# First attention on whole q and k, two heads on the halves of the array, outputs with queries on rows; modulation sums in the projection

## The chip, the core and the metric

One core of one Trainium2 chip runs the whole program. The metric is the device time of one execution in microseconds (us). Five engines run their own instruction streams and meet by semaphores: TensorE (PE; its weight loads are listed as PEld), VectorE (DVE), ScalarE (ACT), GpSimd (POOL) and SyncE (SP), which issues most of the DMAs.

## The reference

Three blocks on a sequence of 2048 rows of 1024: a first block of dilated window attention beside a convolution, a second block with its own attention, a Fourier mixer and a modulation vector, and a mixture of experts. What the change touches is the attention of the first block, the modulation vector of the second, and the start of the experts. Of the first:

```python
z = jnp.einsum('bsd,de->bse', rmsnorm(x, norm_pre_g), w_in)
q, k, v, g_attn, c_h, c_b, c_c, g_conv = jnp.split(z, cuts, axis=-1)
q, k = rope(q, pos), rope(k, pos)             # 12 heads of 64
for window, dilation in ((128, 1), (512, 4), (2048, 16)):
    # positions regrouped by residue mod dilation, blocks of 128 queries;
    # query i sees keys i-128..i of its residue: the own block and the one before
    s = einsum(q_block, keys) * 64 ** -0.5;  masked by the band
    m = max(s);  p = exp(s - m);  den = sum(p);  lse = m + log(den)
    o = (p / den) @ values
attn = sum over the patterns of softmax(lse) * o, times silu(g_attn)
```

The modulation vector is silu(c) @ w_ada + b_ada, with w_ada of 1024 x 6144.

## The kernel before

The program is a row of stages that follow each other; at the end of a stage every engine waits for all of its signals: the projection (Project, 0 to 818.4 us), the first attention (Attend, to 1505.7), the mixing of its outputs, the second block, and the experts (Experts, from about 2760 to the end). Matrices that need more than one reduced-precision product are kept in two parts, hi and lo (the remainder), with products hi x hi, lo x hi and hi x lo (L172 to L174); an f32 operand without such parts is multiplied in one plain f32 matmul.

**Project** walks over column chunks of w_in: for each half of the sequence three chunks of q and k, then the convolution's chunks, then the chunks of v and the gates. For q and k, VectorE and GpSimd apply the rope, TensorE turns the result, ScalarE makes the hi part (act_qk) and VectorE the lo part (dve_qk, L577), and SP stores both into s_qkT in HBM. SP also brings the x tiles (sp_x), the weight pieces (sp_piece, L679) and stores the convolution (sp_conv), in program order. TensorE turns the tokens' rows into hT (pe_to_hT) while it multiplies.

**Attend** works on six pairs of heads. A pair has 48 units of 128 queries: 16 in each of the three patterns. A unit has two key blocks (15 + 12 of the units of a pair) or, for the first block of a residue, one (1 + 4 + 16); `lo` marks which. The steps of a unit are spread over eight iterations, one order on every engine. TensorE's order in iteration i is: the turn of unit i-7's output into rows (pe_rows, L976), the value product of unit i-5 (pe_value, L969; v as the weights, the two heads in the two column halves), the transposes of the probabilities of unit i-3 (pe_turn, L955), and the scores of unit i (pe_score, L943 with q's hi part and L944 with its lo part, for each head, k on all 128 rows with q zero or doubled where it doesn't belong). For d = 4 and 16 the operands of the scores are read with a stride of d. VectorE masks the scores and takes their maximum (L1037), copies outputs (L1050, L1055) and every fifth copy of turned probabilities (L1045). ScalarE makes the exponentials (L994) and the other four copies (L1007). SP stores one row tile per unit (s_o, 288 stores from 16 buffers), which the maximum of 16 units later waits for. GpSimd issues the loads of q and k (5 MB a pair, twice buffered), and SP those of the values.

**Modulation** runs inside Attend, one chunk of 128 columns in every sixth iteration, 48 in all: SP loads 512 KB of w_ada into one of two buffers (sp_load), GpSimd multiplies it by silu(c) (L760) and adds in three more steps (L766 twice, L769), TensorE sums over partitions with a column of ones (L774, between a unit's scores and the next row turn), VectorE adds the bias (L779) and SP stores.

**Experts** begins with a binary search for thresholds on VectorE (dve_search, rounds from L2696), then slots and picks of tokens for the first two experts, and gathers. Weights come in pieces of 1 MB through three raw buffers; ScalarE makes the hi part (L2645) and VectorE the lo part (L2793). The lo parts of the first five pieces are made by GpSimd, which has them as the first of its work in the stage (L2817); the sixth and later ones come to VectorE among the products.

Of the kernel before, what the change touches and what calls it, by code (L numbers as in the profile page):

```python
# [16 lines left out]
P = 128  # L17
# [159 lines left out]
class Core:  # L177


    def __init__(self, nc, ctx, io):  # L180
# [4 lines left out]
        self.s_qkT = dram("s_qkT", 2, 2 * NHP, P, S)  # L185
# [48 lines left out]
class Project:  # L234
# [8 lines left out]
    def __init__(self, core):  # L243
# [17 lines left out]
        self.qkT = [Split(sb(f"qkT_hi{i}", [P, 4, P], F32R), sb(f"qkT_lo{i}", [P, 4, P], F32R)) for i in range(2)]  # L261
        self.vg = [sb(f"vg{i}", [P, BANK]) for i in range(2)]
        self.cc = sb("cc", [P, BANK])
        self.u = sb("u", [P, NC, BANK + 2])
        self.acc = sb("acc", [P, BANK])
        self.sg = sb("sg", [P, BANK])
        self.co = sb("co", [P, BANK])
        self.xT_banks, self.z_banks, self.qk_banks = core.banks[0:2], core.banks[2:6], core.banks[6:8]

# [36 lines left out]

        self.w_in = [s.dma(f"w_raw{i}_in", brought[i]) for i in range(4)]
# [10 lines left out]
        self.qk_hi, self.qk_lo = s.take("qk_hi", nr), s.take("qk_lo", nr)  # L318
        self.qk_st = [s.dma(f"qk{i}_stored", nr) for i in range(2)]
# [35 lines left out]
    def pe(self, w):  # L355
        self.pe_to_hT(w, 0)
        self.pe_to_hT(w, 1)
        for n, t, step, kind, c, follow in self.walk():
            if kind == "conv":
                if step % self.GT == 0:  # L360
                    self.pe_conv(w, n, t, step)
            else:
                self.pe_tokens(w, n, t, step)
                if c < 3 and step:
                    self.pe_qk(w, self.rot_at[n, step] - 1)
            if follow is not None:
                self.pe_to_hT(w, follow)
            if c < 3 and kind == "tokens" and step == self.HT - 1:
                self.pe_qk(w, self.rot_at[n, step])

    def pe_to_hT(self, w, t):
        w.wait_ge(self.core.eye_in, 1)
        w.wait_ge(self.xn_out, t + 1)
        for h in range(2):
# [40 lines left out]
    def pe_qk(self, w, r):  # L415
        bank = self.qk_banks[r % 2]
        w.wait_ge(self.qk_lo, r - 1)
# [7 lines left out]
    def act(self, w):  # L425
# [14 lines left out]
        self.act_norm(w, 2)  # L440
        for n, t, step, kind, c, follow in self.walk():
            if kind == "conv":
                if step % self.GT == 0:
                    self.act_conv(w, self.z_at[n, step], self.conv_at[n, step])
# [44 lines left out]
    def act_qk(self, w, r, c):  # L489
        out, bank = self.qkT[r % 2], self.qk_banks[r % 2]  # L490
        bv = bank[:, :].rearrange("p (k t) -> p k t", k=4)
        w.wait_ge(self.qk_turned, r + 1)
        w.wait_ge(self.qk_st[r % 2], r // 2 * 2)
        for k0, k1, scale in self.qk_scales(c):
            end = w.e.activation(out.hi[:, k0:k1, :], bv[:, k0:k1, :], ACT.Copy, scale=scale)
        end.then_inc(self.qk_hi.h, 1)

    def qk_scales(self, c):
        nq = min(max(NHP - 4 * c, 0), 4)
        return [r for r in ((0, nq, -(HD ** -0.5)), (nq, 4, 1.0)) if r[0] < r[1]]  # L500

# [9 lines left out]
    def act_conv(self, w, z, i):  # L511
        w.wait_ge(self.z_out, z + 1)
        w.wait_ge(self.conv_dve, 7 * (i - 1) + 1)
# [7 lines left out]
    def dve(self, w):  # L521
        w.e.memset(self.u[:, :, 0:2], 0.0).then_inc(self.u_clear.h, 1)
        w.wait_ge(self.small_in, 6)
# [5 lines left out]
        for n, t, step, kind, c, follow in self.walk():  # L529
            if kind == "conv":  # L530
                if step % self.GT == 0:
                    self.dve_conv(w, self.z_at[n, step], self.conv_at[n, step], c)
            elif c < 3:
                self.dve_rotate(w, self.z_at[n, step], self.rot_at[n, step], t)
                if step:
                    self.dve_qk(w, self.rot_at[n, step] - 1, c)
# [4 lines left out]
            if kind == "tokens" and c < 3 and step == self.HT - 1:  # L541
                self.dve_qk(w, self.rot_at[n, step], c)
# [29 lines left out]
    def dve_qk(self, w, r, c):  # L572
        out, bank = self.qkT[r % 2], self.qk_banks[r % 2]
        bv = bank[:, :].rearrange("p (k t) -> p k t", k=4)
        w.wait_ge(self.qk_hi, r + 1)
        for k0, k1, scale in self.qk_scales(c):
            end = w.e.scalar_tensor_tensor(out.lo[:, k0:k1, :], bv[:, k0:k1, :], scale,  # L577
                                           out.hi[:, k0:k1, :].bitcast(F32), ALU.mult, ALU.subtract)
        end.then_inc(self.qk_lo.h, 1)

    def dve_conv(self, w, z, i, j):
# [3 lines left out]
        w.wait_ge(self.z_out, z + 2)  # L585
        w.wait_ge(self.conv_act, 2 * i + 1)
# [19 lines left out]
    def pool(self, w):  # L606
# [34 lines left out]
    def sp(self, w):  # L641
# [8 lines left out]
        self.sp_x(w, 4)  # L650
        for n, t, step, kind, c, follow in self.walk():
# [12 lines left out]
            if kind == "tokens" and c < 3 and step == self.HT - 1:  # L664
                self.sp_qk(w, self.rot_at[n, step], c, t)

# [18 lines left out]
    def sp_qk(self, w, r, c, t):  # L685
        w.wait_ge(self.qk_lo, r + 1)
        for half, tile in enumerate((self.qkT[r % 2].hi, self.qkT[r % 2].lo)):
            w.e.dma_start(self.core.s_qkT[half, 4 * c:4 * c + 4, :, t * P:(t + 1) * P].rearrange("k p t -> p k t"),
                          tile[:, :, :].bitcast(F32)).then_inc(self.qk_st[r % 2].h, 16)
# [13 lines left out]
class Modulation:  # L703
# [6 lines left out]
    def __init__(self, core, sb, banks):  # L710
        self.core, self.banks = core, banks
# [4 lines left out]
        self.part = sb("ada_part", [P, ADA_CHUNK])  # L716
# [38 lines left out]
    def pool_chunk(self, w, n):  # L755
# [3 lines left out]
        w.wait_ge(self.summed, n)  # L759
# [9 lines left out]
        w.e.tensor_tensor(self.part[:, :], wb[:, 0, :], wb[:, 1, :], ALU.add).then_inc(done.h, 1)  # L769

    def pe_sum(self, w, n, bank):
        w.wait_ge(self.one_set, 1)
        w.wait_ge(self.added, (1 + self.SUMS) * (n + 1))
        w.e.matmul(bank[0:1, 0:ADA_CHUNK], self.ones[:, 0:1], self.part[:, :], start=True, stop=True).then_inc(self.summed.h, 1)  # L774
# [53 lines left out]
class Attend:  # L828


    NROWS = 16

    def __init__(self, core, wide):
# [4 lines left out]
        self.slots = []  # L838
        for i in range(2):
            self.slots.append(dict(  # L840
                q_hi=[sb(f"at_qhi{i}{h}", [P, S], F32R) for h in range(2)],
                q_lo=[sb(f"at_qlo{i}{h}", [P, S], F32R) for h in range(2)],
                k=[sb(f"at_k{i}{h}", [P, S], F32R) for h in range(2)]))
# [4 lines left out]
        self.oT = [sb(f"oT{i}", [P, P]) for i in range(3)]  # L848
        self.rows = [sb(f"rows{i}", [P, ROW]) for i in range(self.NROWS)]
        banks = core.banks  # L850
        self.s_banks, self.t_banks, self.o_banks, self.b_banks = banks[0:2], banks[2:4], banks[4:6], banks[6:8]
        self.mod = Modulation(core, sb, self.b_banks)
# [11 lines left out]
        for u in range(N):  # L864
            by = "dve" if u % 5 == 0 else "act"
# [3 lines left out]
        self.b_use, self.b_free = {}, []  # L869
        for i in range(self.steps()):  # L870
            if 0 <= i - 7 < N:
                self.b_use["row", i - 7] = len(self.b_free)
                self.b_free.append(("row", i - 7 + 1))
            if (c := self.mod_chunk(i)) is not None:
                self.b_use["mod", c] = len(self.b_free)
                self.b_free.append(("mod", c + 1))

        self.wide_in = wide.signals("wide_out", D)
        self.band_in, self.cleared = s.dma("band_in", 1), s.take("cleared", 4)
        self.qk_in = [[s.dma(f"qk{i}_{part}_in", self.qk_loads(i, part), pool=True) for part in range(2)] for i in range(2)]  # L880
# [4 lines left out]
        self.valued, self.oT_out = s.take("valued", N), s.take("oT_out", N)  # L885
        self.o_turned, self.row_out = s.take("o_turned", N), s.take("row_out", N)
        self.row_st = [s.dma(f"row{i}_stored", -(-(N - i) // self.NROWS)) for i in range(self.NROWS)]

    def qk_loads(self, slot, part):

        n = sum(1 for hp in range(NHP) if hp % 2 == slot)
        return 7 * n if part == 0 else 7 if slot == 0 else 0

    def steps(self):
        return len(self.units) + 7

# [2062 lines left out]
```

## Time and profile before

| | us |
| --- | --- |
| three runs | 4009.58, 4014.72, 4016.21 (median 4014.72) |
| the profiled execution | 4005.56 |
| its span, first to last instruction | 4003.8 |
| TensorE busy in the span | 3514.3 (88%) |
| VectorE, ScalarE, GpSimd busy | 1861.8 (47%), 1358.0 (34%), 1007.5 (25%) |

Engines' busy times overlap, so they don't add up to the span. A row of the trace's timeline gives the start of an instruction, its length, its engine and line, output <- input, and xN where N records stand together; [n <-X] says that the engine was idle for n us before it until X. TensorE's instructions are pipelined: each one's length includes its way through the array, so a sequence is priced by the distance of the starts. In the windows PEclk is the granted TensorE clock as a part of 2.4 GHz.

### The profile page before, as it was taken

To read this page: it belongs to the slowest core of one execution; us is meant where nothing else is said; L and a number is where in the kernel's file an instruction comes from. 1 tells how busy PE (TensorE), PEld (TensorE's weight loads), DVE (VectorE), ACT (ScalarE), POOL (GpSimd) and SP (SyncE) were. 2 spreads that over 40 slices of the span, in tenths; PEclk is the share of its full clock that TensorE was granted. 3 is DMA by queue.
4 is the path that set the end of the run, shared out by engine and by line. 5 is a ranking of instruction groups with operands and counts; after the bars stand their busy time and mean duration, and the time that the engine had idled before them with its cause. 6 is when DMAs were issued, how large, how long until landed. Compare 5 with 4: busy or idle time off the path is not lost. (4 is left out here: it accounts for less than half of the span.)

```text
span 4003.8 us, 56440 instructions
## 1 busy us (share of the span) xinstructions
PE 3514.3 (88%) x21711; PEld 2951.7 (74%) x21711; DVE 1861.8 (47%) x4393; ACT 1358.0 (34%) x2957; POOL 1007.5 (25%) x1112
## 2 busy tenths in 40 slices
PE   6999999958799996869977598994599999999998
PEld 4788778846677774759954265873599999999997
DVE  3421342034455567852211198224656555555553
ACT  4112311135456562124410155122133333333342
POOL 3100310023333333324410142344112122121221
PEclk9999999979899998989988699996799999999999
DMA  5422441176566636623251454224166666666663
GB/s 162 125 66 92 121 126 61 66 147 173 137 152 158 158 84 242 205 93 93 83 168 20 76 90 83 95 100 139 68 208 213 207 210 211 209 212 207 214 204 112
DMA packets 514530, 559.78 MB, mean 140 GB/s; under 512 B 55252, under 2 KB 437044, under 8 KB 510294
## 3 DMA queue, kind: packets, MB, share of 16 engines
q1 hardware_dynamic: 447782, 475.07, 38.0%
q0 software_dynamic: 60352, 79.78, 10.0%
q8 instruction: 173, 2.83, 0.3%
q10 hardware_dynamic: 6128, 1.32, 0.2%
q14 instruction: 95, 0.78, 0.1%
HBM read 436.90 MB, written 119.10 MB: 139 GB/s over the span
## 5 line engine op out<-in xcount | busy, mean ns | idle before, releaser
L994 ACT ACTIVATE probs<-scores,rows 128x256 f32<-128x256 f32 (+1 forms) x576 | 261.3, 454 | 246.3 <-DVE rows L1037 245.5
L1037 DVE CUSTOM_DVE_ANT_0 scores<-bank,band 128x256 f32<-128x256 f32 (+1 forms) x576 | 187.7, 364 | 297.8 <-PE bank L944 214.4
L172 PE MATMUL bank<-w_hi,hT_hi 128*128 128x512 f32 x768 | 309.0, 402 | 0.9 <-POOL hT_lo L631 0.9
L943 PE MATMUL bank<-at_k,at_qhi 128*128 128x256 f32 (+1 forms) x576 | 233.2, 412 | 82.2 <-DVE rows L1037 47.6
L173 PE MATMUL bank<-w_lo,hT_hi 128*128 128x512 f32 x768 | 304.8, 397 | 0.0
L174 PE MATMUL bank<-w_hi,hT_lo 128*128 128x512 f32 x768 | 304.7, 397 | 0.0
L943 PEld LDWEIGHTS bank<-at_k,at_qhi 128*128 128x128 f32 x576 | 158.4, 275 | 84.4 <-DVE rows L1037 49.3
L2628 ACT ACTIVATE e_sil<-bank 128x256 f32<-128x256 f32 x128 | 49.1, 383 | 489.7 <-PE bank L174 489.6
L944 PE MATMUL bank<-at_k,at_qlo 128*128 128x256 f32 (+1 forms) x576 | 207.9, 368 | 0.0
L760 POOL TENSOR_TENSOR w_ada<-w_ada,c_act 128x1024 f32<-128x1024 f32 x48 | 90.9, 1895 | 420.6 <-DMA b_ada<-in_b_ada 237.9
L2670 DVE TENSOR_TENSOR e_hid<-e_sil,bank 128x256 f32<-128x256 f32 x128 | 53.4, 417 | 270.2 <-ACT e_sil L2628 270.2
L955 PE MATMUL bank<-eye,probs 128*128 128x128 f32 x900 | 167.9, 300 | 10.5 <-ACT probs L994 10.5
L174 PEld LDWEIGHTS bank<-w_hi,hT_lo 128*128 128x128 f32 x768 | 145.4, 189 | 34.5
L558 DVE TENSOR_TENSOR w_lo<-w_raw,w_hi 128x1024 fp32r<-128x1024 f32 x64 | 87.8, 1386 | 178.4 <-ACT w_hi L483 175.9
L172 PEld LDWEIGHTS bank<-w_hi,hT_hi 128*128 128x128 f32 x768 | 145.7, 190 | 33.3 <-issue 1.1
L2848 POOL DMA_INDIRECT out<-e_y,idx x32 | 51.3, 1603 | 472.6 <-DVE e_y L2808 467.7
L173 PEld LDWEIGHTS bank<-w_lo,hT_hi 128*128 128x128 f32 x768 | 145.5, 189 | 32.2
L969 PE MATMUL bank<-probsT,at_v 128*64 128x128 f32 x1800 | 168.5, 297 | 0.0
L944 PEld LDWEIGHTS bank<-at_k,at_qlo 128*128 128x128 f32 x576 | 161.8, 281 | 0.0
L2826 POOL CAST e_hh<-e_hid 128x256 fp32r<-128x256 f32 x128 | 53.6, 418 | 419.5 <-DVE e_hid L2670 419.5
L955 PEld LDWEIGHTS bank<-eye,probs 128*128 128x128 f32 x900 | 97.5, 145 | 61.8 <-issue 50.4
L969 PEld LDWEIGHTS bank<-probsT,at_v 128*64 128x64 f32 x1800 | 96.9, 140 | 47.7 <-issue 27.3
(356 smaller groups left out, 10805.5 us busy)
## 6 DMA issues: line engine op xcount, KB each, us to landing
e_raw<-in_w_gate SPq DMA_DIRECT2D x64, 1024.0 KB, 5.2
e_raw<-in_w_up SPq DMA_DIRECT2D x64, 1024.0 KB, 5.7
e_raw<-in_w_down SPq DMA_DIRECT2D x64, 1024.0 KB, 5.3
w_raw<-in_w_in SPq DMA_DIRECT2D x48, 512.0 KB, 3.8
w_ada<-in_w_ada SPq DMA_DIRECT2D x48, 512.0 KB
s_o<-rows SPq DMA_DIRECT2D x288, 66.0 KB, 3.6
o_in<-s_o SPq DMA_DIRECT2D x48, 396.0 KB, 4.3
s_qkT<-qkT_hi SPq DMA_DIRECT2D x48, 256.0 KB, 2.3
```

The costliest lines, as they stand in the source:

```text
L172: pe.matmul(out, left.hi, right.hi, start=start, stop=False)
L173: pe.matmul(out, left.hi, right.lo, start=False, stop=False)
L174: return pe.matmul(out, left.lo, right.hi, start=False, stop=stop)
L558: w.e.tensor_tensor(to.lo, self.raws[m % 4][:, :, :], to.hi.bitcast(F32), ALU.subtract).then_inc(self.w_lo.h, 1)
L760: w.e.tensor_tensor(wb[:, :, :], wb[:, :, :], self.ca[:, :].unsqueeze(2).broadcast_to([P, ND, ADA_CHUNK]), ALU.mult).then_inc(done.h, 1)
L943: w.e.matmul(out, s["q_hi"][h][:, qs], s["k"][h][:, ks], start=True, stop=False)
L944: end = w.e.matmul(out, s["q_lo"][h][:, qs], s["k"][h][:, ks], start=False, stop=True)
L955: end = w.e.transpose(bank[:, (2 * h + kb) * P:(2 * h + kb + 1) * P], pr[:, h, kb * P:(kb + 1) * P], self.core.eye[:, :])
L969: end = w.e.matmul(bank[h * HD:(h + 1) * HD, 0:P], v[:, blk, h * HD:(h + 1) * HD], pT[:, h, kb, :], start=kb == kb0, stop=kb == 1)
L994: end = w.e.activation(pr[:, h, lo:], sc[:, h, lo:], ACT.Exp, bias=row[:, P + h:P + h + 1], scale=-1.0, accum_out=row[:, P + 2 + h:P + 3 + h])
L1037: end = w.e.tensor_tensor_reduce(sc[:, h, lo:], bank[:, h * 2 * P + lo:(h + 1) * 2 * P], self.band[:, lo:], 1.0, 3e38, ALU.add, ALU.min, r ...
L2826: w.e.tensor_copy(self.h.hi[:, fh, :], self.hid[i % 2][:, :]).then_inc(self.h_hi.h, 1)
```

## The change

1. Project stores q and k whole, as f32, in one copy (s_qkT without the hi/lo axis): the lo part of VectorE (dve_qk) is gone.
2. In Attend the scores of a head are one plain f32 matmul over 64 rows, head 0 on rows 0 to 63 and head 1 on rows 64 to 127, each into its own PSUM bank. GpSimd loads 2 MB of q and k per pair and, for d = 4 and 16, copies q and k by residue within SBUF (4 copies of 128x2048 a pair), so that the score's operands lie contiguous.
3. The value product takes the turned probabilities as weights and moves v's 64 columns, so that queries come out on rows: the oT copies and the row turns are gone, and VectorE copies the rows straight from the output's bank. Every third copy of turned probabilities is VectorE's.
4. The modulation's chunks are moved from Attend to Project, at every second step of most chunks from the second one on; TensorE sums a chunk at the next such place. Its partial sum is double buffered, c and the first chunks are requested behind the x tile 4, ScalarE waits for c before its walk, and the convolution's buffers are shared with the rope's (added waits on rope_out, conv_dve and conv_st).
5. In Experts the lo parts of the first five pieces are VectorE's: two behind the first pick, three behind the turn of the first tokens.

```diff
         self.act_norm(w, 2)                       # ACT, ahead of Project's walk
+        self.mod.act_begin(w)
...
         self.sp_x(w, 4)                           # SP, ahead of Project's walk
+        self.mod.sp_begin(w)
...
-    def dve_qk(self, w, r, c):
...
+            if (c := self.mod_at.get((n, step))) is not None:      # POOL, in Project's walk
+                self.mod.pool_chunk(w, c)
...
+            if (c := self.sum_at.get((n, step))) is not None:      # PE, in Project's walk
+                w.wait_ge(self.h_out, NT if n < len(self.chunks) else 2 * NT)
+                w.wait_ge(self.mod.row_out, c - 1)
+                self.mod.pe_sum(w, c, self.xT_banks[c % 2])
...
+            if (c := self.sum_at.get((n, step))) is not None:      # SP; the next load stands behind it
+                self.mod.sp_store(w, c)
...
         for h in range(2):                        # Attend.pe_score
-            out = bank[:, h * 2 * P + lo:(h + 1) * 2 * P]
-            w.e.matmul(out, s["q_hi"][h][:, qs], s["k"][h][:, ks], start=True, stop=False)
-            end = w.e.matmul(out, s["q_lo"][h][:, qs], s["k"][h][:, ks], start=False, stop=True)
+            own = slice(h * HD, (h + 1) * HD)
+            end = w.e.matmul(banks[h][:, lo:2 * P], q[own, at:at + P], k[own, at - P + lo:at + P], start=True, stop=True)
...
-                end = w.e.matmul(bank[h * HD:(h + 1) * HD, 0:P], v[:, blk, h * HD:(h + 1) * HD], pT[:, h, kb, :],
-                                 start=kb == kb0, stop=kb == 1)
+                end = w.e.matmul(bank[:, own], pT[:, h, kb, :], v[:, blk, own], start=kb == kb0, stop=kb == 1)
...
-    def pe_rows(self, w, u):
-        bank = self.pe_b_bank(w, self.b_use["row", u])
-        w.wait_ge(self.oT_out, u + 1)
-        w.e.transpose(bank[:, 0:P], self.oT[u % 3][:, :], self.core.eye[:, :]).then_inc(self.o_turned.h, 1)
...
+    def pool_residues(self, w, hp, n):
+        d = PATTERNS[n][1]
...
+        for to, tile in zip(self.dilated[n], self.plain[hp % 2]):
+            w.e.tensor_copy(to[:, :].rearrange("p (r j) -> p r j", r=d),
+                            tile[:, :].rearrange("p (j r) -> p r j", r=d)).then_inc(self.by_residue.h, 1)
...
-        for x in range(2):                        # Experts.dve
-            self.dve_mark(w, x)
-            self.dve_pick(w, x)
+        self.dve_mark(w, 0)
+        self.dve_pick(w, 0)
+        for m in range(self.FIRST):               # FIRST = 2
+            self.dve_piece(w, m)
+        self.dve_mark(w, 1)
+        self.dve_pick(w, 1)
+        self.dve_turn(w, 0)
+        for m in range(self.FIRST, self.EARLY):   # EARLY = 5
+            self.dve_piece(w, m)
```

## Rows read from the trace of the kernel before

**Rows 1.** Windows: us, busy PE, PEld, DVE, ACT, POOL, PEclk, DMA, GB/s.
```profile
818.40:869.90 51.50, 6.38 (x30) 5.62 (x28) 10.25 (x22) 5.67 (x18) 13.13 (x17) 0.54 1.01 168
869.90:1505.70 635.80, 575.72 (x4211) 455.23 (x4210) 348.02 (x1816) 373.34 (x1368) 227.84 (x225) 0.93 0.59 144
```

**Rows 2.** Waits in Attend: total us, times, longest.
```profile
DVE scores L1037 <- DMA s_o<-rows: 70.6, 7, 18.7
```

**Rows 3.** Timeline of TensorE, one full unit of the first pattern.
```profile
872.63 0.37 PE L943 MATMUL bank<-at_k,at_qhi 128*128 128x256 f32 x1
...
873.39 0.66 PE L969 MATMUL bank<-probsT,at_v 128*64 128x128 f32 x8
873.99 0.66 PE L955 MATMUL bank<-eye,probs 128*128 128x128 f32 x4
874.40 0.37 PE L943 MATMUL bank<-at_k,at_qhi 128*128 128x256 f32 x1
```

**Rows 4.** Timeline of TensorE, d = 4, with a modulation sum and without.
```profile
1124.79 0.42 PE L944 MATMUL bank<-at_k,at_qlo 128*128 128x256 f32 x1
...
1125.44 0.33 PE L976 MATMUL bank<-eye,oT 128*128 128x128 f32 x1
...
1127.58 0.42 PE L944 MATMUL bank<-at_k,at_qlo 128*128 128x256 f32 x1
1127.82 0.29 PE L976 MATMUL bank<-eye,oT 128*128 128x128 f32 x1
```

**Rows 5.** Timeline of TensorE, second attention: 64-row scores, then transposes.
```profile
2446.01 0.45 PE L2063 MATMUL bank<-w_k,w_qlo 64*128 64x384 f32 x2
2446.39 0.88 PE L2076 MATMUL bank<-eye,w_p 128*128 128x128 f32 x6
```

**Rows 6.** Timeline of TensorE, the router's product.
```profile
2737.65 1.96 PE L2300 MATMUL bank<-w_router,r_hT 128*128 128x16 f32 x16 [0.80 <-ACT r_hT L2328]
```

**Rows 7.** Timeline of GpSimd, the first modulation chunk.
```profile
866.13 1.90 POOL L760 TENSOR_TENSOR w_ada<-w_ada,c_act 128x1024 f32<-128x1024 f32 x1 [34.33 <-DMA b_ada<-in_b_ada]
...
870.27 0.46 POOL L769 TENSOR_TENSOR ada_part<-w_ada 128x128 f32<-128x128 f32 x1
```

**Rows 8.** DMA issues: count, KB each, us to landing; Attend's start, then the page's.
```profile
at_qhi<-s_qkT POOLq DMA_DIRECT2D x4, 512.0 KB, 9.6
...
at_v<-s_v SPq DMA_DIRECT2D x1, 1024.0 KB, 10.8
...
c<-in_c SPq DMA_DIRECT2D x1, 4.0 KB, 10.6
...
e_raw<-in_w_gate SPq DMA_DIRECT2D x64, 1024.0 KB, 5.2
```

**Rows 9.** Timelines of the projection, several engines.
```profile
40.43 0.64 ACT L476 ACTIVATE hT_hi<-h 128x512 fp32r<-128x512 f32 x1 [2.77 <-DVE h L550]
...
112.73 1.29 POOL L637 TENSOR_TENSOR turned<-rotA,rotB 128x512 f32<-128x512 f32 x1 [4.28 <-DVE rotB L568]
...
295.11 0.37 SPq L679 DMA_DIRECT2D w_raw<-in_w_in  x1
297.87 0.60 ACT L508 ACTIVATE vg<-bank 128x512 f32<-128x512 f32 x1 [4.04 <-PE bank L174]
```

**Rows 10.** Timeline of Experts: search rounds, the first pick's end, the first tokens.
```profile
2766.10 0.21 DVE L2696 TENSOR_TENSOR cand<-thr,bits 128x48 int32<-128x48 int32 x1
2769.47 0.21 DVE L2696 TENSOR_TENSOR cand<-thr,bits 128x48 int32<-128x48 int32 x1
2795.97 0.21 DVE L2696 TENSOR_TENSOR cand<-thr,bits 128x48 int32<-128x48 int32 x1
...
2848.02 0.16 DVE L2786 TENSOR_TENSOR weight<-lists 128x2 f32<-128x2 f32 x1
...
2856.65 0.60 ACT L2651 ACTIVATE e_xTh<-bank 128x512 fp32r<-128x512 f32 x1 [70.27 <-PE bank L2583]
```

**Rows 11.** Groups of lines in Experts: busy, mean ns, idle before.
```profile
L2793 DVE TENSOR_TENSOR e_w0l<-e_raw,e_w0h 128x2048 fp32r<-128x2048 f32 x38 | 87.0, 2289 | 41.2 <-ACT e_w0h L2645 40.9
```

More of the change, by code:

```diff
@@ L305, in __init__ @@
         nr, nv, nconv = len(self.rot_at), len(self.vg_at), len(self.conv_at)
+        places = [(n, step) for n in range(1, len(self.order)) if n != len(self.chunks) - 1 for step in range(0, self.HT, 2)]
+        self.mod_at = {places[c]: c for c in range(Modulation.N)}
+        self.sum_at = {places[c + 1]: c for c in range(Modulation.N)}
+        self.sums_before = sum(1 for n, _ in self.sum_at if n < len(self.chunks) - 1)
         self.w_in = [s.dma(f"w_raw{i}_in", brought[i]) for i in range(4)]
@@ L570, in dve_rotate, with dve_conv @@
                           ALU.mult).then_inc(self.rotated.h, 1)
-    def dve_qk(self, w, r, c):
[L573 to L581, printed above, removed]
+    def dve_conv(self, w, z, i, j, rotations):
         e, u, acc, done = w.e, self.u, self.acc, self.conv_dve
@@ L665, in sp @@
                 self.sp_qk(w, self.rot_at[n, step], c, t)
+            if (c := self.sum_at.get((n, step))) is not None:
+                self.mod.sp_store(w, c)
     def sp_x(self, w, t):
@@ L715, in __init__ @@
         self.wa = [sb(f"w_ada{i}", [P, ND, ADA_CHUNK]) for i in range(2)]
-        self.part = sb("ada_part", [P, ADA_CHUNK])
+        self.part = [sb(f"ada_part{i}", [P, ADA_CHUNK]) for i in range(2)]
         self.b = [sb(f"b_ada{i}", [1, ADA_CHUNK]) for i in range(2)]
@@ L837, in __init__ @@
         self.band = sb("band", [P, 2 * P])
[L838 to L843, printed above, removed]
+        pair = lambda name: (sb(name + "_q", [P, S]), sb(name + "_k", [P, S]))
+        self.plain = [pair(f"at{i}") for i in range(2)]
+        self.dilated = {n: pair(f"at_by{PATTERNS[n][1]}") for n in range(1, NP3)}
         self.values = [sb(f"at_v{i}", [P, NT, P]) for i in range(3)]
@@ L884, in __init__ @@
         self.copied = {by: s.take(f"probsT_{by}", counts[by]) for by in counts}
-        self.valued, self.oT_out = s.take("valued", N), s.take("oT_out", N)
-        self.o_turned, self.row_out = s.take("o_turned", N), s.take("row_out", N)
+        self.valued, self.row_out = s.take("valued", N), s.take("row_out", N)
         self.row_st = [s.dma(f"row{i}_stored", -(-(N - i) // self.NROWS)) for i in range(self.NROWS)]
-    def qk_loads(self, slot, part):
-        n = sum(1 for hp in range(NHP) if hp % 2 == slot)
-        return 7 * n if part == 0 else 7 if slot == 0 else 0
     def steps(self):
-        return len(self.units) + 7
-    def mod_chunk(self, i):
-        return i // 6 if i % 6 == 5 and i // 6 < Modulation.N else None
+        return len(self.units) + 6
     def lo(self, u):
@@ L1027, in dve @@
                 self.dve_max(w, i)
-            if (c := self.mod_chunk(i)) is not None:
-                self.mod.dve_row(w, c, self.b_banks[self.b_use["mod", c] % 2])
     def dve_max(self, w, u):
-        sc, bank, row, lo = self.scores[u % 2], self.s_banks[u % 2], self.rows[u % self.NROWS], self.lo(u)
+        sc, banks, row, lo = self.scores[u % 2], self.s_banks[u % 2], self.rows[u % self.NROWS], self.lo(u)
         w.wait_ge(self.scored, u + 1)
@@ L1059, in pool @@
-    def pool(self, w):
-        for step in range(14):
-            self.pool_load(w, 0, step)
-        later = []
-        for i in range(self.steps()):
-            if i % self.per == 10 and i // self.per + 1 < NHP:
-                later = [(i // self.per + 1, step) for step in range(7)]
-            if later and i % 3 == 0:
-                self.pool_load(w, *later.pop(0))
-            if (c := self.mod_chunk(i)) is not None:
-                self.mod.pool_chunk(w, c)
-    def pool_load(self, w, hp, step):
-        parts = 2 if hp == 0 else 1
-        part, step = divmod(step, 7)
-        s, done = self.slots[hp % 2], self.qk_in[hp % 2][part]
+        w.e.tensor_copy(self.rows[u % self.NROWS][:, 0:P], self.o_banks[u % 2][:, 0:P]).then_inc(self.row_out.h, 1)
```

202 lines of the change are left out of this document (85 added, 117 removed).

## The prediction, made before the changed kernel was run

> **What bounds the kernel now.** I read the windows by stage first, then the waits, then timelines of single steps. In the attention stage's main stretch, 869.9 to 1505.7 us, TensorE shows 575.7 of 635.8 us busy, VectorE 348.0, ScalarE 373.3, GpSimd 227.8 [rows 1]: TensorE sets the pace. The rest is mostly one wait: VectorE stands 70.6 us in seven stalls of up to 18.7 us until a row store has landed [rows 2], because 288 small stores share the transfer engines with 5 MB of q and k per head pair, the value loads and the modulation weights. The 51.5 us ahead of it are startup: 6.4 us of TensorE work, the transfer engines full throughout [rows 1].
>
> **Scores, values, turns (gain).** Inside a full unit of the first pattern one period is 1.77 us: score at 872.63, the row turn, eight value records 873.39, four turns 873.99, the next score 874.40 [rows 3]. The pieces priced:
>
> - Turns: four transposes of 128 columns in 0.41 us (873.99 to 874.40) [rows 3]; stays.
> - Scores: before, four matmuls over 256 keys on full rows, two reading q's remainder. After, one plain f32 matmul per head on 64 rows. A plain f32 matmul is two records: a full unit's four value matmuls stand as x8 [rows 3]. With a record of 128 columns at about 0.11, one of 256 takes 0.22 and a head 0.43. Two 64-row tiles side by side: the nearest row is the second attention's score, x2 with 64 rows and 384 columns in 0.45 us [rows 5], about what one alone would need. So I take 0.43 for both heads (bounds: 0.43 and 0.86; 0.21 and 0.43 for a unit with one key block).
> - Switching the array between 64 rows and 128 is a new cost. From that 64-row step to the transposes behind it 2446.01 to 2446.39 [rows 5] is 0.38 us, of which 0.17 us are 384 columns streaming: 0.21, and a first weight load of 0.06 unhidden: 0.25 out. Into the mode I take 0.15 (bounds for both together 0.05 and 0.55).
> - Values: before, eight records with the two heads in separate column halves, 873.39 to 873.99, 0.60 us [rows 3]. After, eight records on the full array, 64 columns each, with a new 128x128 f32 weight tile each. The nearest row is the router product, sixteen records of 16 columns over 128x128 f32 weights in 1.96 us [rows 6]: (1.96 - 0.27)/15 = 0.113 each, so the weight load sets the pace. 8 x 0.113 = 0.90, four for a one-block unit 0.45 (bounds: 0.053 a record if only columns counted, 0.165 if load and stream add).
> - The row turn is gone.
>
> A full unit becomes 0.90 + 0.41 + 0.15 + 0.43 + 0.25 = 2.14 us, a one-block unit 0.45 + 0.21 + 0.15 + 0.22 + 0.25 = 1.28. A head pair has 27 of the first and 21 of the second (15 + 12 and 1 + 4 + 16): 57.8 + 26.9 = 84.7, six pairs 508 us. A unit of the first pattern thus gets slower (1.77 to 2.14); what pays is the d=4 pattern, whose queries and keys lie strided today: from one unit's last score to the next unit's, 1124.79 to 1127.58, is 2.8 us, 2.4 without the sum between [rows 4], plus the stalls. Against 635.8 this is -128.
>
> ScalarE's 373 us fall to about 355 (one copy in three goes to VectorE instead of one in five) and VectorE loses the oT copies: both stay under 508, so TensorE remains the bound. GpSimd's four copies of 128x2048 per pair are not in the trace; its 128x1024 multiply takes 1.90 us [rows 7], so 3.8 each (bounds 2 and 10); they have some 15 units, about 30 us, each time, and hide. If each takes 15 us they show.
>
> **Row stores.** They go behind 2 MB of q and k per pair instead of 5 and no modulation weights. A 1 MB value load takes 10.8 us [rows 8]; sixteen row buffers of 2.1 us cover 34. I let the 70.6 us [rows 2] go; it is inside the -128. If they stay they come back up to +70.
>
> **Startup.** c and 1 MB of modulation weights stand ahead of values, and 14 loads of q and k ahead of both; GpSimd itself waits 34.3 us for the first chunk [rows 7]. After, three things remain in a row: the first halves of q and k (a 512 KB load took 9.6), the first values (10.8) [rows 8] and TensorE's 6.4 us of first scores and turns [rows 1]: 27 instead of 51.5, -24.5 (bounds -5 and -32).
>
> Attention together: -128 - 24.5 = -152.
>
> **Modulation in the projection (cost).** Three parts.
> First, 48 sums in TensorE's stream, which is full there. A step with a sum shows 1124.79 to 1125.44, 0.65 us from the last score to the row turn, one without 1127.58 to 1127.82, 0.24 [rows 4]: 0.41 x 48 = +20 (bounds 10 and 30).
> Second, on SP the next chunk's load is issued behind the convolution's store, which waits for VectorE's last step: today SP comes past it at 295.11 [rows 9]. Then 0.7 of issues, the load (9.6 us for 512 KB with the queues full, 5.2 for 1 MB in the experts [rows 8]; I take 6.7 with two smaller requests around it) and GpSimd's four steps, 866.13 to 870.73 = 4.6 [rows 7], end at 307. TensorE reaches the place of that sum at about 298, when today's first token bank is read (297.87, [rows 9]). Some 8.5 us, and the chunk order has two such places, after each half's convolutions: +17 (12 to 24). Behind the waiting sum stand all products of the projection.
> Third, ScalarE's new wait for c before its walk: the request is issued behind the fourth x tile, at about 38 us, and c landed in 10.6 us [rows 8], while ScalarE had its next work at 40.43 [rows 9]; behind it stand the first hT tiles, so about +10, less 3 for the q and k remainders that VectorE no longer makes: +7 (0 to 12).
> Behind GpSimd's chunk of 4.6 us stands its next rope, for which TensorE waits with its turn of q and k, one step of products later. Ahead of a rope GpSimd is idle for 4.28 us [rows 9], which holds all but 0.3 us of a chunk, and the step of products behind the rope covers that, so I put nothing on it; without this cover it is 0.3 x 48 = 14, and 1 us each, +48, if chunks on GpSimd run longer beside VectorE's own. Sum +44 (20 to 95).
>
> **Experts.** VectorE's search rounds normally take 3.37 us (2766.10 to 2769.47); the next two, while GpSimd makes the early weight remainders, take 26.5 (to 2795.97) [rows 10]: 26.5 - 6.7 = 19.8 us, on the chain. The remainders now go to VectorE behind the picks. Back come two of 2.29 us [rows 11]; only the second one frees the raw buffer for the fifth piece, whose load takes 5.2 us [rows 8] and whose hi part on ScalarE, of the same size, I put at the same 2.3: ScalarE can take the first turned tokens 4.6 + 5.2 + 2.3 = 12.1 us after the first pick (2848.02) instead of the 8.6 seen (2856.65) [rows 10]. -19.8 + 3.5 = -16 (bounds -20 and 0).
>
> **Sum.** The profiled execution took 4005.6 us. 4005.6 - 152 + 44 - 16 = 3881; the runs' median of 4014.7 stands 9 us above it: 3890.
>
> **Where the Trainium skill speaks against it.** The row is the 0.21 us gap behind 64-row tiles [rows 5]. The Trainium skill, "TensorEngine Tiling (Array Packing)", section "Key Properties", says that the array is drained when the tiling changes, so the mode isn't to be switched often; the trace agrees, with that gap. This kernel switches twice in each of 288 units; 0.4 x 288 = 115 us are in my sum for it, and without the drain the sum would come to about 3775. The other: the value records of [rows 3] follow each other at 0.075 and the turns at 0.10, each with a weight load. The Trainium skill, "TensorE: Matmul & The Clock Gate", section "What overlaps and what doesn't", lets a weight load go beside a matmul only in another row group; load and stream would then add to 0.165 a record and the sum would come to about 3985. The turns at 0.10 with full-array loads disagree, so I give it little.
>
> **Rivals.**
> 1. The heads' scores do not run side by side, so the change does only half of what it says: +0.43 and +0.21 a unit, (27 x 0.43 + 21 x 0.21) x 6 = +97, 3985. For: no pair of 64-row tiles runs in this stage today; against: [rows 5]. 0.15, together with value records in which load and stream add.
> 2. The value's weight loads hide and only 64 columns count: -0.06 x 8 x 162 - 0.06 x 4 x 126 = -108; then ScalarE's 355 us come near, and the time is 3785 to 3800. 0.12.
> 3. The row stores still stall: +40 to +70, 3930 to 3960. For: stores keep their number, 288, and every store is many small packets; against: 3 MB less per pair. 0.13.
> 4. Slower: TensorE falls to its lower clock level in attention and stays there. The granted clock is 0.54 in the startup, where TensorE waits, and 0.93 behind it [rows 1]; the changed stage has a gap behind each of 576 switches, which the stage of before has not. At 1.2 instead of 2.4 GHz the 508 us become about 1010, and the time 4385. It decides from 126 of the 506 extra us, a quarter of the stage at the lower level. Against: nothing but TensorE itself paces the stage. 0.07.
>
> **Chances and range.** My forecast 0.53, the rivals 0.15, 0.12, 0.13 and 0.07. Its own range is 3850 to 3935, from the bounds of the drains, startup and the projection. For 8 times in 10 I go from 3800 (part of rival 2) to 3990 (rivals 1 and 3). A measurement here can tell about 0.2%, 8 us. Faster 0.92 (all cases but the fourth rival, less 0.01), within 0.02, slower 0.06 (the fourth rival, less 0.01).
>
> **What would show it.** Right: the attention's main stretch at 480 to 540 us with TensorE over 90% busy; the score pair of a unit in about 0.45 us and x8 value records in 0.9; the wait of VectorE for row stores gone; startup under 30 us; the projection 20 to 60 us longer, with two TensorE waits for a GpSimd chunk of some 8 us each behind the convolutions; all search rounds at 3.4 us. Wrong: score records one behind the other, value records of 0.05 or 0.17 us, ScalarE or VectorE as the releaser of most TensorE idle time, TensorE waiting on GpSimd's residue copies, or the granted clock at 0.5 in the stage.

## The result and the profile after

The changed kernel takes 4279.0 us (median of four runs, 4275.4 to 4280.9) against 4014.3: ratio 1.0668, 95% interval 1.0653 to 1.0683, slower. The forecast was 3890, with 3800 to 3990 as its range.

By stage, from the traces: the projection ends at 863.2 us instead of 818.4 (+44.8, forecast +44); the attention takes 926.3 instead of 687.3 (+239.0, forecast -152); the experts, from the end of the stage before to the last instruction, 1233.2 instead of 1246.2 (-13, forecast -16). So two of three terms came as forecast, and the third missed by 391 us. The page shows where (TensorE's busy tenths and the granted clock in 40 slices of 107 us):

```profile
PE   6999999989999999788798759899489999999998
PEclk9999999955555555599898878999689999999999
```

From 855 to 1818 us the clock stands at 0.5, with TensorE busy for seven to nine tenths and more of each slice. The windows (columns as in [rows 1]) of one stall in the projection and of the attention:

```profile
306.00:313.00 7.00, 0.54 (x3) 0.11 (x2) 0.00 (x0) 0.60 (x1) 4.46 (x5) 0.78 0.62 197
313.00:315.00 2.00, 1.98 (x6) 1.28 (x7) 0.28 (x1) 0.00 (x0) 1.92 (x2) 0.50 0.00 0
315.00:317.00 2.00, 2.00 (x7) 1.57 (x6) 0.00 (x0) 0.00 (x0) 1.84 (x3) 0.56 0.81 226
317.00:319.00 2.00, 2.00 (x10) 1.63 (x9) 0.00 (x0) 0.00 (x0) 1.19 (x2) 1.00 0.13 37
...
863.20:886.40 23.20, 6.82 (x26) 3.48 (x26) 3.95 (x21) 6.87 (x22) 12.60 (x9) 0.57 0.84 274
886.40:1789.50 903.10, 902.46 (x3826) 677.89 (x3826) 300.15 (x1515) 377.89 (x1323) 84.61 (x30) 0.50 0.19 55
```

Read them against each other. Behind a wait of some 6.5 us the projection's products run at 1.2 GHz (0.50) and are at 2.4 again four microseconds later. In the attention TensorE waits in the startup, the clock falls in the same way, and then 903 us of work, 99.9% busy, do not bring it back. Before, the level was 0.50 in that startup too, and 1.00 as soon as the steady units ran. The 0.93 of [rows 1] is not that one rise alone: in six waits in the middle of the stretch, between 907 and 1354 us, the level fell in the kernel before, and each time its units had it back after 10 to 21 us. Its windows around one such wait, of 6.1 us (columns as above):

```profile
1139.00:1145.00 6.00, 1.06 (x4) 1.02 (x4) 1.89 (x8) 1.08 (x4) 2.10 (x2) 0.52 0.67 117
1145.00:1156.00 11.00, 8.72 (x46) 6.32 (x45) 4.79 (x25) 5.31 (x19) 8.11 (x10) 0.50 1.00 224
1156.00:1166.00 10.00, 10.00 (x69) 8.10 (x68) 5.06 (x26) 6.03 (x22) 0.00 (x0) 0.98 0.88 162
```

TensorE's timeline of one unit of the first pattern, after:

```profile
1040.00 1.23 PE L931 MATMUL bank<-at_k,at_q 64*128 64x256 f32 x4
1041.15 1.97 PE L957 MATMUL bank<-at_v,probsT 128*128 128x64 f32 x8
1042.91 1.06 PE L942 MATMUL bank<-eye,probs 128*128 128x128 f32 x4
1043.90 1.23 PE L931 MATMUL bank<-at_k,at_q 64*128 64x256 f32 x4
```

A period is 3.90 us, where [rows 3] had 1.77 and the forecast 2.14. The waits of TensorE in the projection (engine, output, line, what it waited for; us in total, times, longest):

```profile
PE bank L790 <- POOL ada_part L785: 13.1, 2, 6.6
```

These are the two waits behind the convolutions. The start of the experts, VectorE and ScalarE, answering [rows 10]:

```profile
3086.32 0.21 DVE L2656 TENSOR_TENSOR cand<-thr,bits 128x48 int32<-128x48 int32 x1
3089.69 0.21 DVE L2656 TENSOR_TENSOR cand<-thr,bits 128x48 int32<-128x48 int32 x1
...
3114.74 0.16 DVE L2746 TENSOR_TENSOR weight<-lists 128x2 f32<-128x2 f32 x1
...
3129.81 2.04 ACT L2606 ACTIVATE e_xTh<-bank 128x512 fp32r<-128x512 f32 x4
```

Every search round now takes 3.37 us, and the first tokens are taken 15.1 us behind the first pick, not 8.6 as before.

### The profile page after: what moved, and what is told of

It is laid out like the page before. It is cut to its first block and busy times, and to the rows that moved or that the text cites. A ratio compares the mean times of both kernels' runs of the same rounds, so it can differ in the third digit from the quotient of the medians.

```text
span 4277.2 us, 55400 instructions
## 1 busy us (share of the span) xinstructions
PE 3880.8 (91%) x21423; PEld 3187.6 (75%) x21423; DVE 1795.5 (42%) x4080; ACT 1363.9 (32%) x2919; POOL 1068.1 (25%) x1096
## 5 line engine op out<-in xcount | busy, mean ns | idle before, releaser
L957 PEld LDWEIGHTS bank<-at_v,probsT 128*128 128x128 f32 x1800 | 405.0, 326 | 135.9 <-issue 135.3
L957 PE MATMUL bank<-at_v,probsT 128*128 128x64 f32 x1800 | 458.3, 429 | 4.5 <-DMA at_v<-s_v 4.5
L942 PE MATMUL bank<-eye,probs 128*128 128x128 f32 x900 | 251.9, 421 | 1.0 <-ACT probs L975 1.0
L942 PEld LDWEIGHTS bank<-eye,probs 128*128 128x128 f32 x900 | 196.5, 262 | 2.4 <-ACT probs L975 1.8
L931 PE MATMUL bank<-at_by_k,at_by_q 64*128 64x128 f32 (+1 forms) x768 | 184.2, 578 | 0.0
L1057 POOL COPY at_by_q<-at_q 128x2048 f32<-128x2048 f32 x12 | 45.3, 3774 | 493.9 <-PE bank L931 486.7
L776 POOL TENSOR_TENSOR w_ada<-w_ada,c_act 128x1024 f32<-128x1024 f32 x48 | 102.7, 2140 | 200.1 <-DMA b_ada<-in_b_ada 200.1
L931 PEld LDWEIGHTS bank<-at_by_k,at_by_q 64*128 64x128 f32 x768 | 97.1, 310 | 63.5 <-issue 63.5
L988 ACT ACTIVATE probsT<-bank 128x512 f32<-128x512 f32 (+1 forms) x192 | 96.5, 503 | 102.4 <-PE bank L942 100.6
```

Source lines behind the costliest of these rows:

```text
L776: w.e.tensor_tensor(wb[:, :, :], wb[:, :, :], self.ca[:, :].unsqueeze(2).broadcast_to([P, ND, ADA_CHUNK]), ALU.mult).then_inc(done.h, 1)
L931: end = w.e.matmul(banks[h][:, lo:2 * P], q[own, at:at + P], k[own, at - P + lo:at + P], start=True, stop=True)
L942: end = w.e.transpose(bank[:, (2 * h + kb) * P:(2 * h + kb + 1) * P], pr[:, h, kb * P:(kb + 1) * P], self.core.eye[:, :])
L957: end = w.e.matmul(bank[:, own], pT[:, h, kb, :], v[:, blk, own], start=kb == kb0, stop=kb == 1)
L988: w.e.activation(to, src, ACT.Copy).then_inc(self.copied["act"].h, 1)
```

## The experiments

Two theories at first. START: the clock falls because TensorE waits in the startup, and the stage would hold the high level if it found it. MIX: the work of a unit pulls the clock down wherever it starts. The first four kernels each add or put back one piece of work, in one run beside the kernel before (4018.0 on that chip). All kernels but the last three ran once each; what decides between the theories is 250 us and more, and the four runs of the changed kernel lie within 5.4 us.

**Products in the startup.**

```diff
+        self.pe_idle(w, 110)                 # eye x eye into a bank not yet used
         for i in range(self.steps()):
...
                 self.pe_score(w, i)
+                if i < 5:
+                    self.pe_idle(w, 6)
```

> The changed kernel with 140 products of the identity with itself during the attention's startup (110 before the first score, 6 after each of the first five), into a bank that nobody uses yet; the rest is unchanged. Theory START: the clock falls because TensorE waits in the startup, and at the high level it would hold; then the granted clock stays at 1.00, a full unit of the first pattern takes 1.95 us instead of 3.90, the stretch of 903 us about 455, the time about 3830 us. Theory MIX: the work of a unit itself keeps the level low; then the clock falls to 0.50 within some microseconds of the first steady units, the period is 3.9 us again and the time is 4270 to 4290.

Measured: 3886.5 us. The window of the steady stretch, from the first value product (at 902.0; in the changed kernel at 886.4) to its end, and a unit in it:

```profile
902.00:1397.00 495.00, 494.24 (x3828) 378.93 (x3826) 296.51 (x1515) 357.90 (x1326) 80.14 (x28) 1.00 0.34 98
```

```profile
919.79 0.70 PE L938 MATMUL bank<-at_k,at_q 64*128 64x256 f32 x4
920.42 1.11 PE L964 MATMUL bank<-at_v,probsT 128*128 128x64 f32 x8
921.36 0.61 PE L949 MATMUL bank<-eye,probs 128*128 128x128 f32 x4
921.90 0.70 PE L938 MATMUL bank<-at_k,at_q 64*128 64x256 f32 x4
```

The clock is 1.00 from end to end, in the changed kernel's own units. START holds, MIX in this form falls: at the high level the mix keeps it. The unit takes 2.11 us, not the 1.95 that I had from halving 3.90: the low level stretches a unit by 1.85, not by 2. The products themselves lengthen the startup, from 23 to some 41 us.

**Values over 128 columns.**

```diff
-                end = w.e.matmul(bank[:, own], pT[:, h, kb, :], v[:, blk, own], start=kb == kb0, stop=kb == 1)
+                end = w.e.matmul(bank[:, h * P:(h + 1) * P], pT[:, h, kb, :], v[:, blk, :], start=kb == kb0, stop=kb == 1)
```

> The changed kernel with the value product of each head over all 128 columns of the pair's values (both heads' columns, the other head's half of the result is not read) instead of 64; scores and turns unchanged. If it is the new value product (records paced by their weight loads) that keeps the clock low: the granted clock goes to 1.00, a value record still takes about 0.11 us, a unit 1.95 to 2.1, the time 3830 to 3880. If the 64-row scores keep it low: clock 0.50, value records 0.22 us as now, a unit 3.9, time 4280; if wide records cost their columns on top, 4.4 us a unit and 4390.

**Scores over all rows.**

```diff
-            own = slice(h * HD, (h + 1) * HD)
-            end = w.e.matmul(banks[h][:, lo:2 * P], q[own, at:at + P], k[own, at - P + lo:at + P], start=True, stop=True)
+            end = w.e.matmul(banks[h][:, lo:2 * P], q[:, at:at + P], k[:, at - P + lo:at + P], start=True, stop=True)
```

> The changed kernel with each head's scores over all 128 rows of q and k (it adds both heads' products, so the scores are not the reference's); no 64-row tile and no switch of tile shape is left in the stage; values unchanged. If the 64-row tiles or the switches keep the clock low: granted clock 1.00, a full unit about 0.90 + 0.41 + 0.86 = 2.2 us, the stage's stretch about 520 us, the time about 3900. If the value product does: clock 0.50, a full unit about 4.4 us, the time 4380 to 4420.

**The value product of before.**

```diff
-                end = w.e.matmul(bank[:, own], pT[:, h, kb, :], v[:, blk, own], start=kb == kb0, stop=kb == 1)
+                end = w.e.matmul(bank[own, 0:P], v[:, blk, own], pT[:, h, kb, :], start=kb == kb0, stop=kb == 1)
...
+        w.e.transpose(self.s_banks[i % 2][0][:, 2 * P:3 * P], self.oT[u % 3][:, :], self.core.eye[:, :]).then_inc(self.o_turned.h, 1)
```

> The changed kernel with the value product of before (values as weights, the two heads in the two column halves, then a copy and a turn into rows by TensorE); 64-row scores, residues and the rest as changed. If the new value product keeps the clock low: granted clock about 1.00, a full unit 0.60 + 0.41 + 0.2 + 0.6 = 1.8 to 1.95 us, the time 3790 to 3850. If the 64-row scores and switches do: clock 0.50, 3.6 to 3.9 us a unit, the time 4210 to 4290.

Measured: 3891.2, 3855.3 and 3849.4 us. In all three TensorE waits in the startup as in the changed kernel, and the clock is low as the steady units begin; windows from there on, in this order:

```profile
890.00:895.00 5.00, 5.00 (x21) 4.02 (x22) 0.98 (x5) 1.55 (x5) 5.00 (x2) 0.50 0.98 266
895.00:1400.00 505.00, 504.56 (x3807) 389.92 (x3806) 295.54 (x1510) 356.08 (x1320) 81.64 (x29) 1.00 0.33 96
```

```profile
885.00:890.00 5.00, 5.00 (x22) 4.62 (x21) 1.14 (x6) 1.69 (x5) 4.37 (x2) 0.55 0.94 236
890.00:1366.00 476.00, 475.23 (x3802) 458.46 (x3800) 295.29 (x1510) 348.83 (x1318) 80.80 (x28) 1.00 0.35 102
```

```profile
885.00:890.00 5.00, 5.00 (x24) 3.17 (x24) 1.84 (x7) 1.69 (x5) 5.00 (x2) 0.50 1.18 282
890.00:1364.00 474.00, 469.50 (x4090) 302.96 (x4086) 344.59 (x1797) 344.72 (x1318) 81.36 (x29) 1.00 0.35 102
```

I had set the value product against the scores, as if one of them were the cause. Each of the three edits alone (the last brings its row turn with it) brings the clock back within a few microseconds: it takes the narrow value product and the 64-row scores together, beside the turns that all of these kernels have, to leave it low. The switches between tile shapes are not the cause by themselves: the last kernel keeps all 576 and recovers. As a part of the cause they are not excluded, since no kernel here has 64-row scores without them. The last kernel also has the faster unit, 1.92 us (918.24 to 920.16 on its timeline) instead of 2.11: its value records take 0.60 and the row turn 0.20, the new value records 0.94. The first two times missed their forecasts, 3891 above 3830 to 3880 and 3855 below 3900; the level came out as the first case of each said.

So the theory became TWO LEVELS: the changed kernel's units keep whichever level they find. Three kernels test that in the middle of the stage (before on that chip: 4015.0).

**A burst ahead of unit 24**, the startup left as it is.

```diff
+        if u == 24:
+            for _ in range(40):
+                w.e.matmul(banks[0][:, 2 * P:3 * P], self.core.eye[:, :], self.core.eye[:, :], start=True, stop=True)
```

> The changed kernel, its startup unchanged (so the clock is at 0.50 as the stage begins), with 40 products of the identity with itself ahead of the scores of unit 24. Theory TWO LEVELS (the units of the changed stage hold whichever level they find: they don't raise the clock from 0.50 and don't let it fall from 1.00): clock 0.50 up to unit 24, 1.00 from the burst to the end of the stage; some 830 us at half the level become 415, the time is 3860 to 3890. Theory WAIT ONLY (what counts is how the stage began, a burst in the middle does nothing lasting): the clock falls back to 0.50 behind the burst, the time is 4280 to 4300.

Measured: 3909.6 us; above the range, since the remaining units gain a factor of 1.8 and not 2.

```profile
900.00:960.00 60.00, 60.00 (x253) 46.12 (x252) 19.30 (x86) 22.60 (x74) 1.05 (x2) 0.50 0.22 71
960.00:970.00 10.00, 10.00 (x86) 9.76 (x86) 0.61 (x5) 0.07 (x1) 0.00 (x0) 0.95 0.01 2
970.00:1424.00 454.00, 453.37 (x3514) 347.11 (x3512) 273.46 (x1409) 330.91 (x1234) 79.19 (x26) 1.00 0.33 97
```

**A wait ahead of unit 101**, in the first kernel of this section (products in the startup) and in the one with the value product of before.

```diff
+            if i == 101:                         # PE; POOL makes three copies behind the scores of unit 100
+                w.wait_ge(self.gap, 3)
```

> The kernel with the products of the identity in the startup (3886 us, clock 1.00 throughout the stage), with one wait of TensorE added ahead of unit 101: for three copies of 128x2048 on GpSimd, some 11 us. Theory TWO LEVELS: the clock falls in the wait and stays at 0.50 for the remaining 187 units of the stage: those take about 330 us more, the time is 4200 to 4240. If the clock comes back by itself within the stage: 3898 to 3915.

> The kernel with the value product of before (3849 us) and the same added wait of some 11 us ahead of unit 101. If it is the combination of the new value product and 64-row scores that doesn't raise the clock, this one comes back to 1.00 within some 5 us behind the wait as it did behind its startup: 3860 to 3870. If any stage with 64-row scores stays low after a wait in its middle: 4150 to 4200.

Measured: 4163.3 and 3863.1 us. The copies are contiguous and took 1.9 us each, so that the wait was 6.0 and 5.9 us instead of 11. The time of 4163.3 lies below its range: the low level costs 271 us behind the wait and not 330. First the changed units, then those with the value product of before:

```profile
893.00:1069.60 176.60, 176.60 (x1368) 135.62 (x1366) 103.12 (x528) 126.24 (x464) 32.20 (x12) 1.00 0.38 115
1069.60:1075.60 6.00, 0.09 (x2) 0.00 (x0) 0.98 (x5) 1.94 (x7) 5.88 (x4) 0.64 0.75 199
1075.60:1674.00 598.40, 598.32 (x2540) 450.21 (x2540) 198.40 (x1002) 250.21 (x875) 47.03 (x17) 0.50 0.15 45
```

```profile
1047.60:1053.60 6.00, 0.07 (x2) 0.00 (x1) 1.17 (x6) 2.56 (x9) 5.68 (x3) 0.84 0.69 181
1053.60:1056.00 2.40, 2.40 (x11) 1.73 (x13) 0.00 (x0) 0.60 (x1) 0.00 (x0) 0.50 0.05 12
1056.00:1058.00 2.00, 2.00 (x14) 1.03 (x11) 1.17 (x6) 0.00 (x0) 0.00 (x0) 0.50 0.05 10
1058.00:1060.00 2.00, 2.00 (x18) 1.33 (x16) 0.42 (x4) 1.09 (x4) 0.00 (x0) 0.87 0.12 32
1060.00:1062.00 2.00, 2.00 (x20) 1.33 (x19) 1.85 (x9) 0.61 (x3) 0.00 (x0) 1.00 0.12 34
```

One wait of 6 us costs the changed units 277 us (4163.3 against 3886.5), and the others 14 (3863.1 against 3849.4), of which 6 are the wait itself. TWO LEVELS holds: the changed units stayed at 0.50 for 903 us in the changed kernel, up to the burst and for 598 us behind the wait, and at 1.00 wherever it had been raised. That a startup is special falls: a wait in the middle does it too.

**Wide values in the first 16 units alone** (before on that chip: 4012.8).

```diff
+            to, of = (slice(h * P, (h + 1) * P), slice(0, P)) if u < NT else (own, own)
...
+                end = w.e.matmul(bank[:, to], pT[:, h, kb, :], v[:, blk, of], start=kb == kb0, stop=kb == 1)
```

> The changed kernel with the value product over all 128 columns in the first 16 of 288 units alone; no product is added, units 16 to 287 are the changed kernel's. Theory TWO LEVELS: the clock rises to 1.00 within the first units, as it did with wide values in all units, and stays there to the end of the stage in the unaltered ones: 3880 to 3892 us. If wide values have to stay for the level to hold: it falls back behind unit 16, about 4250 to 4280.

Measured: 3876.1 us.

```profile
886.00:890.00 4.00, 4.00 (x19) 2.89 (x17) 0.98 (x5) 1.69 (x5) 4.00 (x2) 0.55 1.20 286
890.00:1382.00 492.00, 491.90 (x3803) 376.93 (x3802) 295.34 (x1509) 355.78 (x1318) 80.83 (x29) 1.00 0.34 98
```

One unit in eighteen, with no product added, gives the changed kernel 403 us back. The startup of this run shows one thing more. Its first scores and turns are the changed kernel's own, and no value product has run yet; behind them the level stood at 1.00 for three microseconds, until it fell again in the wait for the values:

```profile
872.00:879.00 7.00, 5.95 (x24) 3.30 (x26) 3.18 (x17) 4.78 (x16) 3.18 (x1) 0.50 1.02 387
879.40:882.60 3.20, 0.21 (x2) 0.00 (x0) 0.78 (x4) 1.70 (x7) 3.20 (x2) 1.00 1.15 302
882.80:889.40 6.60, 4.96 (x20) 4.01 (x21) 0.98 (x5) 1.50 (x4) 6.60 (x3) 0.50 1.22 290
```

In the changed kernel the same instructions, from 874 us on, left it at 0.50. Of the seven runs with this startup two show the rise, this one and the value product of before with the added wait. So 64-row scores and turns without a value product can raise the level, but don't always.

**The other two terms.** A kernel with the value product of before, the products in the startup, and no modulation sum at the first step behind the convolutions; then the same without the products in the startup; then the kernel before with the experts' edit alone.

```diff
-        places = [(n, step) for n in range(1, len(self.order)) if n != len(self.chunks) - 1 for step in range(0, self.HT, 2)]
+        places = [(n, step) for n in range(1, len(self.order)) if n != len(self.chunks) - 1 for step in range(0, self.HT, 2)
+                  if step or self.order[n][1] == "conv" or self.order[n - 1][1] != "conv"]
```

> The kernel with the value product of before, with the products of the identity in the startup, and without a modulation sum at the first step behind the convolutions (the next place is two steps later). If the two waits of TensorE for GpSimd's chunk behind the convolutions cost 6.6 us each and about 2 us each at the lower clock behind them: 17 us less than 3849, and some 4 us less in the startup: 3825 to 3835. If the waits only move to the next place: 3840 to 3850.

> The value product of before in the changed kernel, and no modulation sum at the first step behind the convolutions; no products of the identity. If the last run's 15 us in the attention's startup were the 110 products of the identity standing ahead of the first scores, and its 17 us in the projection the two waits: 3830 to 3836 us. If the longer startup came from the shorter projection (stores and loads meet): 3845 to 3852.

> The kernel before with the experts' part of the change alone (the early weight remainders on VectorE behind the picks). The changed kernel's experts took 13 us less, all search rounds at 3.37 us and the first tokens 15.1 us behind the first pick instead of 8.5. If that is this edit's doing: 3999 to 4004 us against 4015. If it came from the other parts (a later or emptier queue of transfers): 4010 to 4016.

Measured: 3849.1 us, ratio to before 0.9588 (0.9575 to 0.9601); 3838.4 us, ratio 0.9582 (0.9569 to 0.9594); 3999.1 us, ratio 0.9976 (0.9965 to 0.9988), which is 5 to 14 us. The first landed in the range of its second case, 3840 to 3850, but not for that case's reason: the projection gave its 17 us back (its products end at 844.8, in the kernel with the value product of before at 861.7), but the stage's startup grew by as much, from 23 to 40 us, since the 110 products stand ahead of the first scores. The second, without them and 2 us above its range, has the startup short again:

```profile
843.30:866.00 22.70, 7.36 (x30) 3.80 (x30) 3.96 (x21) 6.88 (x22) 12.67 (x9) 0.60 0.86 277
866.00:885.00 19.00, 19.00 (x146) 11.94 (x144) 11.03 (x49) 10.06 (x33) 5.65 (x2) 0.85 0.40 99
885.00:1345.00 460.00, 455.24 (x3969) 293.75 (x3967) 335.37 (x1756) 336.46 (x1290) 80.57 (x28) 1.00 0.36 105
```

The projection ends at 843.3 there, and TensorE's two waits for GpSimd's chunk are gone from its waits. Its ratio is the lower of the two, but their intervals overlap, and the single run with the value product of before has the same (3849.4 against 4018.0, 0.958): what the two waits cost is read from the traces, not from these totals. The experts' edit alone came as expected and shows rounds of 3.37 us and 1233.2 us from the stage before to the end, the changed kernel's figure.

## Why the prediction was wrong

The step that failed is the granted clock of the attention. The sum prices every record from rows at the high level and so puts 508 us on a stretch that took 903 at 0.50; the case that it would not be the high level is the fourth rival: "Against: nothing but TensorE itself paces the stage." That premise was true, TensorE is 99.9% busy, and it is no argument: the level did not follow from TensorE being busy. The rival had the right place and the right sign, at 0.07, and not the reason: it laid the fall on the gaps behind the switches between tile shapes, but with products in the startup and with 16 wide units the stage holds 1.00 with its 576 switches in it. The fall came in the startup's wait, as in the kernel before; new was that the units did not raise the level again. Its price was 506 us and is 408 (903 against 495): at 0.50 the stretch takes 1.82 times as long, not twice. The question that I did not ask of [rows 1] is which work raised the level from 0.54 to 0.93; the change thinned that work out on two sides, scores and values, and putting back either is enough.

The Trainium skill, "TensorE: Matmul & The Clock Gate", section "What's actually happening", has a throttled default that activity releases. In the projection the trace agrees (0.50 to 1.00 behind a wait); in the attention, if activity is read as the profile's busy share, it disagrees: 902.46 of 903.10 us busy at 0.50.

The rest, step by step:

- **The sum itself.** With the clock at 1.00 the changed kernel takes 3886.5 (products in the startup) or 3876.1 us (16 wide units), against 3890. The second is the fairer comparison, since the first holds 18 us of longer startup that the sum doesn't have. The steady stretch is 495 us (forecast 508), a full unit 2.11 (2.14): values 0.94 (0.90), scores with the switch behind them 0.63 and turns with the switch ahead of the scores 0.54, together 1.17 (1.24). Two figures of the rivals are a little off their own working: (27 x 0.43 + 21 x 0.21) x 6 is 96 and not 97, and 508 us at half the clock are 1016 and not 1010.
- **Scores side by side, weight-bound values.** Right; rivals 1 and 2 fall. The four score records with the switch behind them take 0.63 us, less than four records of 0.22 in a row. Scores over all rows, which do run in a row (0.86 us) but need no switch, make a full unit 2.15 us and the stretch from the first value product on 482 us (883.8 to 1366), 13 shorter than 495 although it begins at the low level: over the stage the switches cost a little more than the halves save.
- **Row stores.** Right: VectorE's longest waits at the high level (products in the startup) are for TensorE, and no row store is among them, where [rows 2] had 70.6 us:

```profile
DVE scores L1016 <- PE bank L938: 168.7, 193, 2.2
DVE probsT L1024 <- PE bank L949: 30.1, 67, 1.0
DVE scores L1016 <- ACT probs L982: 1.3, 6, 0.2
```

- **Residue copies and startup.** GpSimd's copies took 3.77 us (3.8) and hid; the startup 23.2 us (27).
- **Projection.** +44.8 for +44, with other parts, so the agreement is luck. The two waits are 13.1 us and not 17; what they cost beyond that is the low clock behind each, four microseconds at half speed. A sum lengthens the distance between two products from 0.23 to 0.64 us, and that between a turn and a product from 0.03 to 0.51; in eight places two sums stand together, 0.85. On average that is 0.40 a sum (0.41). ScalarE waited 2.96 us for c, and it cost nothing: the turn of q and k that TensorE began at 96.6 us begins at 95.7. The remaining 12 us, which the sum has no term for, are mostly products at 0.42 to 0.44 instead of 0.23 us: more of them run at the low level, here behind the two waits and behind the turns of q and k, for which TensorE waits as long as before (14.3 us in six waits, in both kernels). Why the level fell behind more of these waits stays open.
- **Experts.** -13 for -16: the rounds came as forecast, but the tokens are taken 6.5 us later and not 3.5: ScalarE takes the fifth piece only 13.3 us behind the first pick.

## What to carry to other kernels

Before taking work out of a stage that TensorE paces, look in the windows at where the granted clock rises behind a wait and which instructions run there; if the change thins out just these, price the stage at both levels and ask whether the level can come back. A stage that holds 2.4 GHz but doesn't raise the clock to it is a trap that one wait of 6 us springs, and a little other work, here 16 units with wider products or 40 products of the identity, opens it. The same edit can be worth -3% or +7% by nothing but that.

## What the runs showed of the hardware

- The same instructions ran 903 us at 0.50 and 495 us at 1.00, each level from end to end, TensorE busy over 99% in both. The startup or a wait of 6.0 us in the middle led to the first; products of the identity, 110 ahead or 40 in the middle, to the second.
- The wait that loses the level and the work that regains it are separate things: projection products, full-row scores, 128-column values and the value product of before each raised it within 4 to 7 us of work behind a wait.
- It stays open what in a unit decides: the runs say that the narrow values and the 64-row scores together don't raise the clock and that with either put back it rises, not which property of theirs counts. The turns and the switches were never varied by themselves, and a startup of 64-row scores and turns alone raised it, for three microseconds, in two of the seven runs that have one. Nor was it tried how short a wait is harmless.
